# Expert search over 72 candidate sums, with indices looked up in f16

**Trace summary.** One profiled execution on the slowest core, in us unless ns is written; L12 is line 12 of the kernel. 1 busy time (PEld: TensorE's weight loads), 2 busy tenths in 40 slices (PEclk: granted clock), 3 DMA queues, 4 the chain that ended last, 5 costly groups with the idle time before them and its releaser, 6 DMA issues. The chain is left out here.

```text
span 3485.9 us, 54537 instructions
## 1 busy us (share of the span) xinstructions
PE 3237.3 (93%) x20435; PEld 1974.0 (57%) x20435; DVE 2573.2 (74%) x5334; ACT 1313.3 (38%) x2581; POOL 1024.4 (29%) x1074
## 2 busy tenths in 40 slices
PE   7999986898999887999999999996999999999997
PEld 4668652664466544656565565653555555555554
DVE  4222653444432699999999999986888888888887
ACT  3000552321200224677676677652222222222222
POOL 0000000000000003988999899862111111111110
PEclk9999998777999999999999999998999999999998
DMA  3220887324222353878888777889887877877873
GB/s 146 96 96 31 289 301 308 135 97 159 98 77 77 134 192 138 255 266 292 282 282 283 266 279 270 284 320 385 304 294 283 305 295 281 304 294 283 302 287 150
DMA packets 213104, 803.41 MB, mean 230 GB/s; under 512 B 33824, under 2 KB 92320, under 8 KB 169088
## 3 DMA queue, kind: packets, MB, share of 16 engines
q1 hardware_dynamic: 176000, 531.81, 41.9%
q0 software_dynamic: 36864, 268.45, 21.9%
HBM read 665.19 MB, written 201.98 MB: 249 GB/s over the span
## 5 line engine op out<-in xcount | busy, mean ns | idle before, releaser
L1682 PE MATMUL psum<-arena 128*128 128x400 f16 x6144 | 1099.4, 337 | 47.4 <-DVE arena L1730 46.9
L2039 PE MATMUL psum<-arena 128*128 128x400 f16 x6144 | 1049.4, 332 | 24.3 <-DVE arena L2085 24.3
L1682 PEld LDWEIGHTS psum<-arena 128*128 128x128 f16 x6144 | 598.2, 99 | 477.1 <-DVE arena L1730 55.7
L2039 PEld LDWEIGHTS psum<-arena 128*128 128x128 f16 x6144 | 596.5, 97 | 477.1 <-DVE arena L2085 24.7
L1654 POOL TENSOR_SCALAR arena<-arena 128x128 f16<-128x128 f16 x800 | 712.2, 903 | 54.9 <-DVEq L1860 26.4
L116 POOL DMA_INDIRECT arena<-in_experts,arena x256 | 300.3, 1173 | 1178.1 <-DVE arena L149 1081.6
L135 ACT ACTIVATE arena<-arena 128x1 f32<-128x1 f32 x256 | 51.6, 202 | 915.3 <-DVE arena L128 915.1
L149 DVE SCALAR_TENSOR_TENSOR arena<-arena 128x1024 f32<-128x1024 f32 x256 | 330.4, 1291 | 17.6 <-issue 3.2
L2092 DVE TENSOR_TENSOR arena<-arena,psum 128x800 f32<-128x800 f32 x256 | 251.9, 984 | 108.0 <-PE psum L2039 108.0
L128 DVE CUSTOM_DVE_ANT_0 arena<-arena 128x1024 f32<-128x1024 f32 x256 | 311.3, 1218 | 18.9 <-DMA arena<-in_experts,arena 17.9
L1911 ACT ACTIVATE arena<-arena 128x128 f16<-128x128 f16 x800 | 245.1, 388 | 85.6 <-DVE arena L1868 85.5
(11 more groups left out here) (230 smaller groups left out, 3505.5 us busy)
## 6 DMA issues: line engine op xcount, KB each, us to landing
arena<-in_u_feat SPq DMA_DIRECT2D x128, 512.0 KB, 6.9
arena<-in_experts SPq DMA_DIRECT2D x128, 512.0 KB, 5.3
scratch_acts<-arena SPq DMA_DIRECT2D x128, 400.0 KB, 5.0
arena<-scratch_gates SPq DMA_DIRECT2D x32, 1600.0 KB, 8.0
arena<-scratch_acts SPq DMA_DIRECT2D x128, 400.0 KB, 6.5
scratch_gates<-arena SPq DMA_DIRECT2D x48, 1024.0 KB, 6.7
out_k_win_sample<-in_cache_k SPq DMA_DIRECT2D x32, 1022.0 KB, 21.1
out_v_win_sample<-in_cache_v SPq DMA_DIRECT2D x32, 1022.0 KB, 21.6
```

Of the source, the lines that this page charges most:

```text
L1682: last = pe.matmul(psum[:, 2 * p + k, 0:SLD], w[:, s, q, :], xs[:, q, k * SLD:(k + 1) * SLD], start=q == 0 and w is u_hi and xs is x_hi, s ...
L2039: last = pe.matmul(psum[:, 2 * (n % BANKS) + i, 0:SLD], w[:, s, k, q * P:(q + 1) * P], hs[:, s, k, i * SLD:(i + 1) * SLD], start=k == 0 an ...
```

**Old kernel.**

| | before |
|---|---|
| median of three runs | 3493.36 us (3487.78 to 3494.72) |
| the profiled execution | 3487.69 us, span 3485.9 us |
| TensorE, VectorE, ScalarE, GpSimd busy | 93%, 74%, 38%, 29% of the span |
| first expert product L1682, 6144 matmuls | busy 1099.4 us, 47.4 us idle before |
| last expert product L2039, 6144 matmuls | busy 1049.4 us, 24.3 us idle before |
| MAX8, FIND_INDEX8, MATCH_REPLACE8 over 256 sums (128 rows) | 406, 413, 409 ns each |
| the same over 128 keys | 276, 280, 273 ns each |
| pair sums L1775, one-hot L1795, product L1802, reductions L1808 and L1814 | 2.28 to 2.29 us each |
| one-hot rows: VectorE L1868, GpSimd L1654 | 353 and 903 ns each |

**Computes.**

```python
v1, i1 = lax.top_k(s1, PEER_TOPK)            # 16 of 128 keys
v2, i2 = lax.top_k(s2, PEER_TOPK)
cand = (v1[..., :, None] + v2[..., None, :]).reshape(n, PEER_HEADS, PEER_TOPK * PEER_TOPK)
cidx = (i1[..., :, None] * N_KEYS + i2[..., None, :]).reshape(n, PEER_HEADS, PEER_TOPK * PEER_TOPK)
sv, si = lax.top_k(cand, PEER_TOPK)          # 16 of 256 sums
e = jnp.take_along_axis(cidx, si, axis=-1)
g = jax.nn.softmax(sv, axis=-1)
...
act = jax.nn.gelu(jnp.einsum('nd,nhkd->nhk', xb, u[eb]), approximate=False)
y = jnp.einsum('nhk,nhkd->nd', (gb * act), v[eb])
```

**Modification.** Of the 256 sums of a head, 72 are formed, in four blocks: rows 0 and 1 with 16 and rows 2 and 3 with 8 second keys, rows 4 to 7 with 4, rows 8 to 15 with 1. A place among the 72 is turned back into a row (three shifts and maxima) and a column (place minus a bound). Row and column become f16, the one-hot test and the product with the indices run on f16 tiles with the choice j outside and head innermost, and three f16 additions and a last one into f32 take the place of each reduction. GpSimd writes a table of 16 x 128 counts in f16 ahead of the step loop, and VectorE's first low half waits for it. The names and places of the tiles that only declare them are left out.

```diff
@@ -1473,6 +1473,8 @@
 
 
 TILES = [0, TT] + list(range(2, TT)) + [1]
+PAIR_BLOCKS = ((0, 2, 16, 0), (2, 2, 8, 32), (4, 4, 4, 48), (8, 8, 1, 64))
+NPAIR = 72
 PIECES = 23
 EXP_PIECE = 15
 
...
@@ -1638,9 +1645,12 @@
         @block.gpsimd
         def _(pool):
             pool.iota(iota_i, pattern=[[1, P]], base=0, channel_multiplier=0).then_inc(iota_ready, 1)
-            pool.wait_ge(iota_ready, 1)
+            count16 = at(hot_word, 16, P).bitcast(I32)
+            pool.iota(count16, pattern=[[1, 16], [0, P]], base=0, channel_multiplier=0).then_inc(iota_ready, 1)
+            pool.wait_ge(iota_ready, 2)
             pool.tensor_copy(iota, iota_i).then_inc(iota_ready, 1)
-            pool.wait_ge(iota_ready, 2)
+            pool.tensor_copy(j16, count16).then_inc(iota_ready, 1)
+            pool.wait_ge(iota_ready, 4)
             pool.memset(m["row_sums"][:, 0, :], 0.0).then_inc(sums_cleared, 1)
 
             def first_hots(unit):
@@ -1734,7 +1744,7 @@
                 tile = TILES[j]
                 rows = NS if tile == TT else P
                 r = slice(0, rows)
-                where = best_i.rearrange("p (h k) -> p h k", h=PH)
+                where = places[:, 0, :].rearrange("p (h k) -> p h k", h=PH)
 
                 def key_greatest(first, half):
                     for i in range(half * PH, half * PH + PH):
@@ -1772,10 +1782,11 @@
 
                 def add_pairs():
                     both = val[r].rearrange("p (h f) k -> p h f k", f=2)
-                    dve.tensor_tensor(sums[r].rearrange("p h (a b) -> p h a b", a=16),
-                                      both[:, :, 0, :].unsqueeze(3).broadcast_to([rows, PH, 16, 16]),
-                                      both[:, :, 1, :].unsqueeze(2).broadcast_to([rows, PH, 16, 16]), ALU.add)
-                    dve.tensor_copy(idx_f[r], idx[r])
+                    for first, na, nb, c0 in PAIR_BLOCKS:
+                        dve.tensor_tensor(sums[r, :, c0:c0 + na * nb].rearrange("p h (a b) -> p h a b", a=na),
+                                          both[:, :, 0, first:first + na].unsqueeze(3).broadcast_to([rows, PH, na, nb]),
+                                          both[:, :, 1, 0:nb].unsqueeze(2).broadcast_to([rows, PH, na, nb]), ALU.add)
+                    dve.tensor_copy(idx16[r], idx[r].rearrange("p (h f) k -> p f k h", f=2))
                     dve.drain()
 
                 def last_places():
@@ -1784,34 +1795,67 @@
                     sum_places(8)
 
                 def places_to_parts():
-                    dve.tensor_scalar(parts_i[r, 0, :], best_i[r], 4, None, ALU.logical_shift_right)
-                    dve.tensor_scalar(parts_i[r, 1, :], best_i[r], 15, None, ALU.bitwise_and)
+                    for k, shift in ((1, 4), (2, 3), (3, 2)):
+                        dve.tensor_scalar(places[r, k, :], places[r, 0, :], shift, None, ALU.logical_shift_right)
                     dve.drain()
-                    dve.tensor_copy(parts[r], parts_i[r])
+                    dve.tensor_copy(place[r], places[r])
                     dve.drain()
+                    first, second = parts[r, 0, :], parts[r, 1, :]
+                    dve.scalar_tensor_tensor(out=first, in0=place[r, 2, :], scalar=-2.0, in1=place[r, 1, :],
+                                             op0=ALU.add, op1=ALU.max)
+                    dve.drain()
+                    dve.scalar_tensor_tensor(out=first, in0=place[r, 3, :], scalar=-8.0, in1=first,
+                                             op0=ALU.add, op1=ALU.max)
+                    dve.drain()
+                    dve.scalar_tensor_tensor(out=first, in0=place[r, 0, :], scalar=-56.0, in1=first,
+                                             op0=ALU.add, op1=ALU.max)
+                    dve.drain()
+                    dve.tensor_scalar(bound[r, 0, :], first, 8.0, 16.0, ALU.mult, ALU.add)
+                    dve.tensor_scalar(bound[r, 1, :], first, 4.0, 32.0, ALU.mult, ALU.add)
+                    dve.drain()
+                    dve.tensor_tensor(bound[r, 0, :], bound[r, 0, :], bound[r, 1, :], ALU.min)
+                    dve.drain()
+                    dve.scalar_tensor_tensor(out=bound[r, 0, :], in0=first, scalar=16.0, in1=bound[r, 0, :],
+                                             op0=ALU.mult, op1=ALU.min)
+                    dve.drain()
+                    dve.scalar_tensor_tensor(out=bound[r, 0, :], in0=first, scalar=56.0, in1=bound[r, 0, :],
+                                             op0=ALU.add, op1=ALU.min)
+                    dve.drain()
+                    dve.tensor_tensor(second, place[r, 0, :], bound[r, 0, :], ALU.subtract)
+                    dve.drain()
+                    dve.tensor_copy(parts16[r], parts[r].rearrange("p s (h k) -> p s k h", h=PH))
+                    dve.drain()
 
                 def one_hot(k):
-                    hot = (one_hot0, one_hot1)[k]
-                    dve.tensor_tensor(hot[r], parts[r, k, :].unsqueeze(2).broadcast_to([rows, P, 16]),
-                                      m["io16"][r].unsqueeze(1).broadcast_to([rows, P, 16]), ALU.is_equal)
+                    dve.tensor_tensor((one_hot0, one_hot1)[k][r],
+                                      parts16[r, k].rearrange("p k h -> p (k h)").unsqueeze(1).broadcast_to([rows, 16, P]),
+                                      j16[r], ALU.is_equal)
                     dve.drain()
 
                 def select_indices(k):
-                    index = idx_f[r].rearrange("p (h f) k -> p h f k", f=2)
-                    o = (one_hot0, one_hot1)[k][r].rearrange("p (h k) j -> p h k j", h=PH)
-                    dve.tensor_tensor(o, o, index[:, :, k, :].unsqueeze(2).broadcast_to([rows, PH, 16, 16]), ALU.mult)
+                    o = (one_hot0, one_hot1)[k][r].rearrange("p j (k h) -> p j k h", h=PH)
+                    dve.tensor_tensor(o, o, idx16[r, k].unsqueeze(2).broadcast_to([rows, 16, 16, PH]), ALU.mult)
                     dve.drain()
+
+                def collect(k):
+                    o = (one_hot0, one_hot1)[k][r]
+                    for n in (8, 4, 2):
+                        dve.tensor_tensor(o[:, 0:n, :], o[:, 0:n, :], o[:, n:2 * n, :], ALU.add)
+                        dve.drain()
+                    dve.tensor_tensor(picks[r, k, :].rearrange("p (h k) -> p k h", h=PH),
+                                      o[:, 0, :].rearrange("p (k h) -> p k h", h=PH),
+                                      o[:, 1, :].rearrange("p (k h) -> p k h", h=PH), ALU.add)
 
                 def first_parts():
                     if order.get(tile, 0) >= 1:
                         dve.wait_ge(picks_turned, order[tile])
-                    dve.tensor_reduce(picks[r, 0, :], one_hot0[r], AX.X, ALU.add)
+                    collect(0)
                     dve.drain()
 
                 def picks_and_gates():
                     dve.wait_ge(exp_done, j + 1)
                     dve.tensor_reduce(den[r, 0, :], gate[r], AX.X, ALU.add)
-                    dve.tensor_reduce(picks[r, 1, :], one_hot1[r], AX.X, ALU.add)
+                    collect(1)
                     dve.drain().then_inc(top_used, 1)
                     dve.reciprocal(den[r, 1, :], den[r, 0, :])
                     dve.drain()
@@ -1870,7 +1914,7 @@
                     if i % 4 == 3:
                         last.then_inc(hots_ready, 1)
 
-            dve.wait_ge(iota_ready, 2)
+            dve.wait_ge(iota_ready, 4)
             dve.wait_ge(sums_cleared, 1)
             low_part(0)
             for n in range(PK):
```

More of the change, by code:

```diff
@@ L1534, in expert_inputs @@
         gates = at(word, 2, PK, HALF); word += PK * P
-        top_in = at(word, 2 * PH, PK); one_hot0 = at(word, P, 16); word += 2048
-        sums = at(word, PH, 256); one_hot1 = at(word, P, 16); word += 2048
+        half_words = lambda word, n, *shape: at(word, n).bitcast(F16).rearrange(
+            {2: "p (a b) -> p a b", 3: "p (a b c) -> p a b c"}[len(shape)],
+            **dict(zip("abc", shape)))
+        top_in = at(word, 2 * PH, PK); one_hot0 = half_words(word, 1024, 16, P); word += 2048
+        sums = at(word, PH, NPAIR); one_hot1 = half_words(word, 1024, 16, P)
+        place = at(word, 4, P); parts = at(word + 4 * P, 2, P); bound = at(word + 6 * P, 2, P); word += 1024
+        j16 = half_words(word, 1024, 16, P); word += 1024
         val = at(word, 16, 16); word += 256
         idx = at(word, 16, 16).bitcast(U32); word += 256
-        idx_f = at(word, 16, 16); word += 256
+        idx16 = half_words(word, 128, 2, 16, PH); word += 128
         best = at(word, PH, 16); word += P
-        best_i = at(word, P).bitcast(U32); word += P
-        parts_i = at(word, 2, P).bitcast(U32); word += 2 * P
-        parts = at(word, 2, P); word += 2 * P
+        places = at(word, 4, P).bitcast(U32); word += 4 * P
+        parts16 = half_words(word, P, 2, 16, PH); word += P
         picks = at(word, 3, P); word += 3 * P
@@ L1549, in expert_inputs @@
         iota = at(word, P // 2).bitcast(F16); word += P // 2
```

(1 more changed line is left out.)

**Predicted.** The prediction took VectorE to bound the expert stage, with TensorE next: 22 us from three dense tiles plus 27 from six steady ones, less 3 for GpSimd's counting, made 46 us, hence 3447 us, 8 in 10 between 3428 and 3471.

**Outcome.** New time over old: 0.9818, so faster.

| | before | after |
|---|---|---|
| median | 3491.22 us (4 runs, 3487.78 to 3494.72) | 3429.25 us (4 runs, 3424.0 to 3433.21) |
| ratio | | 0.9818, 95% interval 0.9806 to 0.983 |
| span of the profiled execution | 3485.9 us | 3431.4 us |
| expert stage, first GpSimd instruction to first matmul of the last product | 2406.69 - 1157.71 = 1248.98 us | 2352.83 - 1164.07 = 1188.76 us |
| last product, matmuls | 1049.43 us | 1048.83 us |

The medians differ by 62.0 us. The two profiled spans differ by only 54.5 us because the part ahead of the changed stage was 6.4 us longer in the profiled execution of after (1164.07 against 1157.71 us). Inside the expert stage the change saved 60.2 us, and after it nothing moved.

A forecast was written before the change was run, and what follows sets the result against it.

The forecast's parts named there:

- VectorE as the limit, and TensorE behind it: Expert search and first expert product: VectorE is as full as TensorE; once it is relieved, TensorE sets the pace.
- The work taken off, 11 us a tile: VectorE's search: net 11 us saved a tile if f16 passes take half the time (0.75), 4 us at the f32 rate.
- the trees' saving: f16 additions replacing VectorE's reductions: 1.7 us saved at half the time, about 0.6 us more cost at the f32 rate.
- that of the pair sums: VectorE's pair sum in the search: falls from 2.29 to about 0.9 us.
- That this is far more than TensorE can use: Expert stage: eleven us times nine tiles is about 100 us off VectorE, more than TensorE can use.
- What TensorE would use of it, 27 us of the six steady tiles: Steady steps: a 160 us window can give back 5 to 7 us; 27 us taken for six tiles.
- Where TensorE waited: First expert product: TensorE waits for VectorE's low half, which queues behind the search pieces; no separate size given.
- The dense tiles, 22 us, and 3 us given back at the start: Three dense tiles gain 22 us; longer GpSimd counting ahead of the first low half costs 3 us.
- GpSimd held up by f16 passes: GpSimd's one-hot rows at 1.15 instead of 0.90 us would make it slowest, about 3520 us; slower outcome 0.04.
- The total: Whole kernel: 46 us gained, 3447 us, 8 in 10 between 3428 and 3471; faster 0.91.

The follow-up runs named there:

- work put back: The change plus eight f32 passes of 1024 elements a tile on VectorE over data nothing reads: 3497.93 us, ratio to before 1.0018.
- 72 sums alone: The changed kernel with its one-hot rows, products and reductions put back to f32; the 72 sums and their decoding stay: 3457.15 us, ratio to before 0.9899.
- f16 look-up alone: The changed kernel with 256 sums and their two bit operations as before; f16 one-hot rows, products and trees stay: 3456.94 us, ratio to before 0.9904.
- still less work: The change with decoding cut to one shift and one cast and index products left out, so wrong experts are fetched: 3410.84 us, ratio to before 0.9769.

**Why the prediction named the right limit and too small a gain.**

**The main cause** of the 62 us (3491.22 to 3429.25) is VectorE's time for the search, which set the pace of the expert stage. When eight f32 passes over unused data, 9.8 us a tile, gave that time back and left the rest of the change as it was, the kernel took 3497.9 us, and the whole gain was gone. The gain ends where TensorE is full: when most of the decoding and the products with the indices were left out, which took another 39.1 us off VectorE in the 96 steady steps, these became only 3.1 us shorter, with TensorE busy for all of their 865.1 us.

**VectorE as the limit, and TensorE behind it**: right. TensorE's idle time in the steady steps went from 26.2 to 1.6 us.

**The work taken off, 11 us a tile**: nearly right, 9.9 by the rows. Scans of 72 instead of 256 sums saved 7.7 us (7.5 forecast), the four f16 passes 4.2 (4.6). The decoding added 3.7 us of busy time and some 0.7 us of gaps (4 forecast for both). Too large were the trees' saving, 0.7 us instead of 1.7, as their short additions cost 354 to 435 ns for 256 and 512 elements, and that of the pair sums, 1.1 instead of 1.4. Whether an f16 pass takes half the time of an f32 one was left open, with 0.75 for it; it does nearly so: 2048 elements in 1214 to 1252 ns instead of 2280 to 2287. The Trainium skill (VectorE: DVE Perf Modes, Side-by-side: where the cycles go for N=2048 bf16) has about 1224 ns for 2048 bf16 elements in the 2x mode and about 2293 in the 1x mode; the trace's f16 and f32 passes agree with these.

**That this is far more than TensorE can use**: it was hardly more. The forecast counted some 100 us in nine tiles. In the six steady ones the rows give 59 us; of these VectorE's slower one-hot rows (375 instead of 353 ns) took back 10.0 us and its longer idle time 8.1, which leaves 41 us, close to the 39.8 us that the steady steps gave.

**What TensorE would use of it, 27 us of the six steady tiles: this step failed.** Measured were 39.8 us in the 96 steady steps. The prediction had read a window of 160 us with 1075 matmuls: 5.1 us of it were idle, and at TensorE's full rate, 705 matmuls in 100 us, 7.5 us would be free; it wrote 5 to 7. Over the 908 us of the steady steps that is 29 us by idle time alone and 43 us by the full rate; it took 27, below both, with no row behind the discount. There was nothing to discount: in two windows of after, TensorE is busy for 160.00 of 160 us. The gain in the steady steps has two parts, 24.6 us less idle time and 15.3 us less busy time for about the same matmuls. Of the second, some 11.9 us (an estimate, from the granted clock in windows of 1 us) were work at half the clock right behind the five waits for the picks; after the change the clock was 1.00 in the whole stretch. So the waits had cost more than their idle time.

**Where TensorE waited**: half right. The prediction named the product's wait for its low half. That wait belongs to the dense steps, where it fell from 42.1 to 27.5 us. In the steady steps, which hold two thirds of the gain, TensorE waited for the picks of the next tile at their transpose, 20.8 us before and 1.6 after. The cause is the same late VectorE, but there were two deadlines, and the second stood below the first among the waits of the whole stage, with its 20.8 us.

**The dense tiles, 22 us, and 3 us given back at the start**: the sum, 19, is close to the measured 19.6 us, in part because two misses cancel. The longer counting on GpSimd delayed the first low half by only 0.6 us (5.4 instead of 4.8 us after the stage's first instruction), as the low half had waited for its data and ScalarE until nearly then; so the dense tiles themselves gave some 20.2 us.

**GpSimd held up by f16 passes**, the way to a slower kernel: did not come. Its one-hot rows went from 903 to 915 ns, and it did not become the limit.

**The total**: 3447 us was forecast with 3428 to 3471; the median of 3429.25 us lies at the very edge of the range, and the ratio of 0.9818 times 3491.22 gives 3427.7 us, just below it. The gain was 62 us instead of 46, and 12.8 of the 16 us are those of the steady steps.

**What to carry to other kernels.**

The room of a waiting engine is to be read from its full rate, not from its idle time alone: here idle time gave 29 us, the full rate 43, and 39.8 came. Work saved by rows is not yet time: of 59 us that the rows took off VectorE in the steady steps, 10 went to another of its operations that became slower and 8 to gaps. Short dependent operations cost more than their busy time, here some 75 ns a link, so a chain that replaces a long pass is to be counted with its gaps. Waits are to be split by stretch and by place before a deadline is named: the longest sum of this stage lay in a fifth of its time.

**What the runs showed of the hardware that was not expected.**

TensorE's granted clock fell in the steady steps only at the end of a stretch in which TensorE stood still, or right behind it. In the kernel before, each of the five waits for the picks brought some 3 to 7 us at 0.50, the 1.2 GHz level, and after some us of work at that level the clock was at 1.00, 2.4 GHz, again. The first of them, in three windows (columns as above):

```profile
1534.00:1537.00 3.00, 0.00 (x0) 0.00 (x0) 2.93 (x3) 2.31 (x3) 2.83 (x5) 0.96 0.38 158
1538.00:1543.00 5.00, 5.00 (x17) 2.57 (x18) 4.78 (x8) 1.44 (x3) 5.00 (x5) 0.50 0.93 334
1545.00:1548.00 3.00, 3.00 (x30) 2.09 (x29) 2.95 (x9) 1.87 (x7) 1.37 (x2) 1.00 0.93 304
```

The kernel with the work put back had five such falls, the one with the 72 sums alone four, the one with the f16 look-up alone two; after, and with still less work, there was none. The length of the wait alone does not tell: with the f16 look-up alone TensorE waited 2.77 us up to 1620.8 us and the clock stayed at 1.00, and again 2.77 us up to 2067.1 us and it fell to 0.50. What decides stays open.

GpSimd's one-hot row of 128 elements, the same instruction in all kernels, took between 872 and 939 ns: 872 with the least work on VectorE, 886 with the f16 look-up alone, 903 before, 915 after, 936 with the work put back and 939 with the 72 sums alone. VectorE's own one-hot row moved too, between 345 ns with the work put back and 382 with the least work on VectorE (353 before, 373 after). What slows either was not tried.
